# One operation replaced on GpSimd: the weighting of attention probabilities by a scalar-pointer multiply instead of a multiply with a broadcast tensor

## The diff under test

The multiply on GpSimd is issued as a tensor-scalar operation, whose second factor is one float32 of each partition, read through a pointer. Before it was a tensor-tensor operation whose second input was the same 128x1 column repeated to the full width. What is computed, its order, its place and its semaphores stay as they were.

```diff
--- before.py
+++ after.py
@@ -1524,8 +1524,8 @@
                 n, g = m // 2, m % 2
                 pool.wait_ge(rcr, m + 1)
                 for kvh, br, c, w in weighted(n, on_scalar=False):
-                    last = pool.tensor_tensor(p_of(n, g, kvh)[:, c:c + w], p_of(n, g, kvh)[:, c:c + w],
-                                              rc[:, m % NSLOT, br, kvh:kvh + 1].to_broadcast([P, w]), ALU.mult)
+                    last = pool.tensor_scalar(p_of(n, g, kvh)[:, c:c + w], p_of(n, g, kvh)[:, c:c + w],
+                                              rc[:, m % NSLOT, br, kvh:kvh + 1], None, ALU.mult)
                 last.then_inc(normd, 1)
             pool.wait_ge(turned, first_group[NSU - 2])
             gather_rows(pool, M, A, range(3))
```

## What the kernel has to compute

```python
SEQ, NSA_HEADS, NSA_KV_HEADS, NSA_HEAD_DIM, WINDOW, SEL_BLOCK, SEL_TOPK = 1024, 8, 2, 64, 512, 64, 16

def masked_softmax(s, mask):
    s = jnp.where(mask, s.astype(jnp.float32), -1e30)
    m = jnp.max(s, axis=-1, keepdims=True)
    e = jnp.where(mask, jnp.exp(s - m), 0.0)
    return e / jnp.maximum(jnp.sum(e, axis=-1, keepdims=True), 1e-30)
...
# win_attend; cmp_attend and sel_attend have the same form with other keys and masks
    s = jnp.einsum('bhgtd,bshd->bhgts', qg, k).astype(jnp.float32) * (NSA_HEAD_DIM ** -0.5) - slopes[None, :, :, None, None] * dist
    p = masked_softmax(s, mask)
    return jnp.einsum('bhgts,bshd->bhgtd', p.astype(v.dtype), v)
...
def nsa_merge(g, o_cmp, o_slc, o_win, dtype):
    o = g[0] * o_cmp + g[1] * o_slc + g[2] * o_win
```

## Baseline

| | |
|---|---|
| time, median of 3 runs | 1998.53 us (1997.24 to 1999.2) |
| the profiled execution's own time | 1997.24 us |
| its span, first to last instruction | 1995.5 us |
| mean granted TensorE clock | 0.975 |
| busy in the span: TensorE, VectorE, ScalarE, GpSimd | 95%, 34%, 26%, 25% |
| from 405 to 440 us: TensorE, ScalarE, GpSimd busy | 24.58, 28.55, 12.32 of 35 us |
| from 480 to 520 us | 40.00, 29.51, 19.98 of 40 us |
| from 520 to 560 us | 40.00, 28.19, 18.37 of 40 us |
| from 600 to 640 us | 37.29, 30.92, 12.84 of 40 us |
| the changed line: instructions, first and last start | 116, from 406.9 to 653.1 us |

### Profiler output for the unedited kernel

The page is one execution under the profiler, slowest core; times in us unless marked ns, Lnnn a source line. Parts: engine busy times, 40 slices in busy tenths (PEclk is TensorE's granted clock), DMA queues, the critical chain, the costliest instruction groups (busy, mean ns, idle before and its releaser), DMA issues. The chain is left out here.

```text
span 1995.5 us, 26094 instructions
## 1 busy us (share of the span) xinstructions
PE 1895.2 (95%) x10662; PEld 1538.7 (77%) x10662; DVE 676.6 (34%) x1546; ACT 522.6 (26%) x1178; POOL 492.2 (25%) x458
## 2 busy tenths in 40 slices
PE   7999999979999699999969979999999999999997
PEld 5888887845555487777758878888888888888885
DVE  5231202567765233334230073300332133123213
ACT  3311212377777334334320150010000000001002
POOL 3222222235443211211102162222222222222224
PEclk9999999989999799999979999999999999999998
DMA  4011222030000675656413011111111111111112
GB/s 136 22 43 53 69 59 64 26 127 1 1 1 1 232 241 181 221 180 227 154 47 122 18 38 43 43 43 43 42 43 43 43 43 43 42 43 43 45 51 85
DMA packets 113630, 149.73 MB, mean 75 GB/s; under 512 B 21584, under 2 KB 99320, under 8 KB 105256
## 3 DMA queue, kind: packets, MB, share of 16 engines
q1 hardware_dynamic: 104296, 80.95, 13.5%
q0 software_dynamic: 9216, 67.11, 9.9%
HBM read 139.96 MB, written 12.27 MB: 76 GB/s over the span
## 5 line engine op out<-in xcount | busy, mean ns | idle before, releaser
L278 PE MATMUL PS<-Z,ring 128*128 128x258 f32 x1152 | 258.2, 380 | 0.0
L1830 PE MATMUL PS<-Z 128*128 128x256 f32 (+1 forms) x1024 | 244.1, 385 | 0.0
L278 PEld LDWEIGHTS PS<-Z,ring 128*128 128x128 f32 x1152 | 218.2, 189 | 32.9
L278 PE MATMUL PS<-hT,ring 128*128 128x258 f32 x992 | 226.1, 385 | 7.4 <-DMA ring<-in_w_out 6.8
L1830 PEld LDWEIGHTS PS<-Z 128*128 128x128 f32 x1024 | 186.1, 190 | 42.6 <-issue 20.3
L278 PEld LDWEIGHTS PS<-hT,ring 128*128 128x128 f32 x992 | 189.9, 192 | 37.1 <-DMA ring<-in_w_out 6.9
L2376 ACT ACTIVATE Z<-PS 128x516 f32<-128x516 f32 x80 | 48.1, 601 | 641.4 <-PE PS L278 641.4
L241 POOL TENSOR_TENSOR Z<-ring 128x512 f32<-128x512 f32 x36 | 47.0, 1306 | 596.0 <-PE PS L278 532.5
L278 PE MATMUL PS<-Z 128*128 128x258 f32 x832 | 187.1, 380 | 0.0
L278 PEld LDWEIGHTS PS<-Z 128*128 128x128 f32 x832 | 157.5, 189 | 23.9
L2396 DVE TENSOR_TENSOR Z<-PS,Z 128x516 f32<-128x516 f32 x96 | 66.8, 696 | 314.8 <-PE PS L278 314.8
(11 more groups left out here) (381 smaller groups left out, 2681.7 us busy)
## 6 DMA issues: line engine op xcount, KB each, us to landing
ring<-in_w_ff_up SPq DMA_DIRECT2D x32, 512.0 KB, 5.3
ring<-in_w_ff_down SPq DMA_DIRECT2D x32, 512.0 KB, 3.9
ring<-in_w_in SPq DMA_DIRECT2D x9, 1024.0 KB, 5.2
X<-in_x_prompt SPq DMA_DIRECT2D x8, 1024.0 KB, 11.0
srow<-in_state_nsa_win SPq DMA_DIRECT2D x16, 256.0 KB, 5.4
out_y_prompt<-X SPq DMA_DIRECT2D x8, 512.0 KB
out_win_sample<-in_state_nsa_win SPq DMA_DIRECT2D x1, 4088.0 KB
out_kv_prompt<-Z SPq DMA_DIRECT2D x8, 256.0 KB, 2.0
```

The source lines that it names most:

```text
L278: last = nc.tensor.matmul(M.PS[:, bank_of(M, n, e) + c, 0:CW], a[:, k, :], b[:, k, c * CW:(c + 1) * CW], start=e in (M1, M2, M5) and k == ...
L1830: last = nc.tensor.matmul(out, w1s[:, v, half, 2 * r + e, :], x2[seg][:, r, v, :, e, half:half + SEG[seg]], start=(j == 0), stop=(j == 15))
```

## On the chip

New time over old: 1.0058, so slower.

| | before | with the scalar-pointer multiply |
|---|---|---|
| median of 8 runs | 1998.87 us (1996.22 to 2004.04) | 2012.47 us (2005.02 to 2014.37) |
| ratio to before, 95% interval | 1 | 1.0058 (1.0044 to 1.0073) |
| span of the profiled execution | 1995.5 us | 2011.5 us |
| mean granted TensorE clock | 0.975 | 0.969 |

By the ratio the kernel became slower by 0.58%, about 11.6 us. The means of the two sets of runs are 11.8 us apart, the medians 13.6 us and the two profiled executions 16.0 us: the profiled execution of before, at 1997.24 us, is among the faster of its runs, so differences between the two profiles are somewhat larger than the mean effect.

What follows compares the result with a forecast made beforehand. The prediction took TensorE to bound the attention stage, with GpSimd's multiplies mostly off the path. Gains of 0.5 + 0.1 + 0.3 = 0.9 us went with a forecast of 1997.6 us, range 1994.5 to 2000.5 us.

Steps and rivals of the forecast that it cites:

- the duration of the new form: GpSimd's multiply in the attention stage: about 0.55 of the old, so roughly 104 us of 116 instructions fall by some 46 us.
- the sum (0.5 + 0.1 + 0.3 us): Gains on the path, from two TensorE waits and the multiplies before the first cache gather: 0.9 us together.
- the wait that was to lose 0.5 us: TensorE's wait for GpSimd's multiply at 439.94 us, 1.89 us long; ScalarE's share, ending at 439.45 us, limits the gain.
- the one that was to lose 0.1 us: TensorE's wait for GpSimd's multiply at 653.89 us, 1.04 us long; ScalarE's share, ending at 653.79 us, limits the gain.
- the three last multiplies before the first gather: GpSimd's last multiplies, 1.01 us together, before the gather issued at 653.55 us: perhaps 0.3 us shorter.
- The rival: Scalar-pointer multiply slower on GpSimd than two-tensor form: at 1.5 times the duration about 2024 us; chance of slower 0.08.
- 2.1 us over, and over some 12 of the 16 units: The rival's price: a 5.21 us unit with 0.5 us margin overruns by 2.1 us, in some 12 attention units.
- The chance given to slower, 0.08: Whole kernel slower by over 0.2%: 0.08, beside 0.80 for within 0.2% and 0.12 for faster.
- most of GpSimd's time there is off the path: Attention stage: nearly all of the some 46 us that GpSimd's multiplies were to save lies off the path.
- The two places where TensorE had waited for GpSimd: Attention stage before the change: TensorE waited for GpSimd's multiply only at 439.94 us (1.89 us) and 653.89 us (1.04 us).
- the idle time of GpSimd between two groups: Attention stage: GpSimd was said to be idle for 2 to 10 us between two groups of rescaling multiplies.

## Looking back

### Why the prediction was wrong

**The main cause of the measured outcome.** GpSimd's tensor-scalar multiply takes 1.5 times as long as the tensor-tensor multiply that it replaced (2841 ns against 1896 ns at 128x1024), and in 9 of the 16 units the multiplies of the unit's second half then end after TensorE is ready to transpose it. TensorE's idle time in the attention stage rose from 18.92 to 24.03 us, and its matmuls ran at a somewhat lower granted clock. With the new form in the second halves alone the kernel took 1.0052 times the time before (1.0034 to 1.0071), much as with the whole change (1.0058). With it in the first halves alone it took 0.9988 (0.9973 to 1.0003).

**The step that failed was the duration of the new form.** The prediction took GpSimd's masking pass (1041 ns at 1024 columns), which also reads one tensor, as the measure of every one-input operation, and put the new multiply at 0.55 of the old. But the masking pass takes (1041 - 718) / 384 = 0.84 ns for a column and the tensor-scalar multiply 2.50 ns. Both have one tensor input, so that the number of inputs does not give the rate on this engine. With a constant in place of the pointer, which leaves the probabilities unweighted, the slope stayed at 2.50 ns, so the pointer was not what made it slow either. All gains of the sum (0.5 + 0.1 + 0.3 us) hung on this one term and turned round with its sign: the wait that was to lose 0.5 us went from 1.89 to 3.69 us, the one that was to lose 0.1 us from 1.04 to 1.22 us, and the three last multiplies before the first gather, which were to lose 0.3 us, from 1.01 to 1.62 us. The other seven waits behind GpSimd are new.

The Trainium skill, GPSIMD Engine Reference, Engine selection, says that two-input elementwise work is about twice slower on GpSimd than on VectorE and that "1-input is roughly line-rate". The trace of before agrees with the first half: in other stages an addition or subtraction of two full tensors took GpSimd 1306 ns at 128x512 and VectorE 696 ns at 128x516. The masking pass agrees with the second: 718 ns for 640 columns, where VectorE's copy of 512 columns took 688 ns. The tensor-scalar multiply (1882 ns for 640 columns) does not, and there the measurement decides. The same page of the Trainium skill, Elementwise — side-by-side cycle accounting, gives 4497 ns for an addition of two tensors at 2048 columns; my estimate from it is 2.2 ns for a column. The trace agrees where both inputs are full tensors (2357 ns at 1024 columns, 2.3 ns for a column, in the norms); the old form, whose second input was one column repeated, was faster at 1896 ns.

**The rival was right in its mechanism and too large in its price.** The prediction named the other side: a multiply with a scalar pointer that is slower, at 1.5 times the duration, with 0.5 us of margin in the widest units, and a kernel of about 2024 us. The duration came out at exactly this factor, and the kernel at 2012.47 us. The step that was too large is "2.1 us over, and over some 12 of the 16 units": it carried the margin of one unit to units with other shapes. In the changed kernel TensorE waits 9 times for GpSimd's multiply, 13.5 us in all, so 1.5 us each. It does not wait for it once between 521 and 620 us, where the second unit of 1024 columns, both of 896 and the first of 640 come. There GpSimd still ends in time, as this timeline of the changed kernel shows:

```profile
555.63 7.32 POOL L1527 TENSOR_SCALAR X<-X,misc 128x896 f32<-128x896 f32 x4 [3.69 <-DVE misc L1627]
...
563.76 0.65 PE L1695 MATMUL PS<-X,misc 63*64 63x256 f32 x4
564.34 1.09 PE L1682 MATMUL PS<-ident,X 128*128 128x128 f32 x8
```

GpSimd ends at 562.95 us and TensorE turns to the unit at 564.34 us, 1.4 us later and without a pause. Waits also replaced one another: 10.6 us more behind GpSimd became only 5.11 us more idle time of TensorE. The chance given to slower, 0.08, was too small for a term that no row of the trace had measured.

**What was read rightly.** TensorE bounds the stage, and most of GpSimd's time there is off the path: 27.83 us more of it in the first halves moved nothing. The two places where TensorE had waited for GpSimd are among the nine where it waits now. So is the first of the widest units, with its small margin of 0.5 us before, where the 2.74 us by which the group grew became a wait of 2.23 us. One reading was off: the idle time of GpSimd between two groups, said to be 2 to 10 us, goes down to 0.61 us in the profile before, so that some of the longer groups now run straight into the next one (at 440.3 us in the changed kernel).

**More was lost than the pauses themselves.** The stage lost 5.11 us of TensorE's time to pauses and 7.78 us to slower matmuls, at a granted clock of 0.93 against 0.96. In the profile of the kernel with the slow form in the second halves alone, the idle time rose as much (to 23.97 us), but the busy time by 1.74 us only (to 242.24 us). With the old form padded by a second pass, busy time rose by 6.63 us (to 247.13 us) and idle time to 23.59 us. So the part of the clock differs between executions; the part of the pauses does not. The wait of the first unit of 1024 columns shows it: 2.23 us in the changed kernel, with a granted clock of 0.50 from 522 to 524 us; 2.24 us with the slow form in the second halves alone, and 1.00 from 521 to 524 us. The prediction had no term for the clock.

**Form or duration.** The old form with a pass behind it that only takes time (2789 ns together) took 1.0053 times the time before (1.0036 to 1.0070). So it is the duration that costs. Contention with the other engines is not seen: in the stage VectorE's busy time went from 170.94 to 171.13 us and ScalarE's from 192.79 to 193.51 us.

**What stays open.** Behind the attention stage the profiled execution of the changed kernel took 1341.5 us and that of before 1336.4 us. These 5 us recur: the three other kernels whose second halves ran longer (the slow form there alone, the old form padded, the constant for the pointer) took 1341.9, 1341.7 and 1341.8 us there, and the one with the slow form in the first halves 1338.4 us. Most of the difference is there when the output projection begins, 384.9 us behind the stage before and 388.9 us in the changed kernel; a stretch of 10 us near the end of the decode stage at a granted clock of 0.63, against 0.84 before, is part of it. What brings it is not shown. Nor can one profile give the loss of the stage to a microsecond: the stage began between 396.7 and 400.8 us in the six profiles, although nothing ahead of it had been changed.

### What to carry to other kernels

Take the duration of an operation from that operation on that engine, and where no row has it, let the chances say so: the one-input masking pass of GpSimd ran at three times the rate of the one that came in. Before a helper engine's work is made longer or shorter, find which of its instructions is the last that the bounding engine waits for, and read the margin there for every shape; the same 28 us of GpSimd's time cost nothing in one half of a unit and about 10 us in the other. Where TensorE runs without a gap, reckon with more than the pause itself: in some of the profiles, not in all, its matmuls were slower for a while behind it.

### What the runs showed of the hardware that was not expected

- On GpSimd a float32 tensor-scalar multiply from 128 partitions takes 2.50 ns for a column with a pointer (2841 ns at 1024, 1882 ns at 640) or a constant (2771 and 1810 ns). The tensor-tensor multiply by a repeated column takes 1.67 ns (1896 and 1256 ns), and the masking pass 0.84 ns (1041 and 718 ns).
- A tensor-tensor addition of two full tensors took 2357 ns at 128x1024 in the norms, still less than the tensor-scalar multiply of one tensor:

```profile
L417 POOL TENSOR_TENSOR X<-X,Z 128x1024 f32<-128x1024 f32 x16 | 37.4, 2357 | 70.9 <-DVE Z L436 70.9
```

- After a pause of 2.23 us of TensorE, which had been busy before, transposes of 0.27 us took 0.42 us some 2 to 4 us later, at a granted clock of 0.50; after a pause of 2.24 us at the same place in another kernel the clock stayed at 1.00.
